# Order of the exponential and the transpose copy on ScalarE in the attention loop of a two-block transformer kernel

**Profile.** How to read it: one execution, slowest core, us unless ns; L and a number is a source line. 1 busy time by engine, 2 the same in 40 slices (tenths; PEclk the granted TensorE clock), 3 DMA queues, 4 the chain that set the end, 5 groups by cost and what they waited for, 6 DMA issues and landing times.

```text
span 1673.5 us, 20824 instructions
## 1 busy us (share of the span) xinstructions
PE 1584.4 (95%) x7854; PEld 1327.2 (79%) x7854; DVE 927.4 (55%) x1486; ACT 627.5 (37%) x869; POOL 31.7 (2%) x24
## 2 busy tenths in 40 slices
PE   5899999999998999999999899877999999999999
PEld 5788787888876788888887758876887788888887
DVE  6344475545444777777434767898755444444322
ACT  6241434332233444444324345552554333223211
POOL 0000000000000000000001000110000000000000
PEclk9999999999998999999999899998999999999999
DMA  6302221222222122222322212110102222222222
GB/s 234 136 36 101 73 73 51 101 101 100 100 76 101 45 103 96 96 95 99 123 108 104 91 36 100 51 51 26 51 27 76 76 100 100 100 100 97 104 101 75
DMA packets 24747, 147.06 MB, mean 88 GB/s; under 512 B 2499, under 2 KB 4931, under 8 KB 8172
## 3 DMA queue, kind: packets, MB, share of 16 engines
q1 hardware_dynamic: 24684, 146.21, 24.7%
HBM read 144.07 MB, written 2.13 MB: 87 GB/s over the span
## 4 chain that ended last, share of the span: by engine, by line
PE 83%; DVE 10%; ACT 4%; issue 2%; DMA 0%; DVEq 0%; SPq 0%; ACTq 0%
PE bank L1603 25%; PE bank L1605 25%; PE bank L1604 25%; PE bank L1715 2%; PE bank L1697 2%; ACT w_hi L564 2%; DVE w_lo L995 1%; PE bank L1921 1%; PE bank L1704 1%; DVE z L1445 1%; DVE sel L1388 1%; DVE st L1387 1%; PE bank L1952 1%; DVE z L1444 1%; DVE aT L1423 0%
## 5 line engine op out<-in xcount | busy, mean ns | idle before, releaser
L995 DVE TENSOR_TENSOR w_lo<-raw,w_hi 128x2048 fp32r<-128x2048 f32 x120 | 274.9, 2291 | 393.3 <-ACT w_hi L564 392.9
L1603 PE MATMUL bank<-h_hi,w_hi 128*128 128x512 f32 (+1 forms) x1200 | 476.7, 397 | 9.6 <-DVE h_lo L1064 8.6
L1605 PE MATMUL bank<-h_hi,w_lo 128*128 128x512 f32 (+1 forms) x1200 | 470.1, 392 | 0.0
L1604 PE MATMUL bank<-h_lo,w_hi 128*128 128x512 f32 (+1 forms) x1200 | 469.9, 392 | 0.0
L564 ACT ACTIVATE w_hi<-raw 128x2048 fp32r<-128x2048 f32 x129 | 246.3, 1909 | 354.1 <-PE bank L1605 351.9
L1603 PEld LDWEIGHTS bank<-h_hi,w_hi 128*128 128x128 f32 (+1 forms) x1200 | 226.2, 188 | 63.0 <-DVE h_lo L1064 8.5
L1605 PEld LDWEIGHTS bank<-h_hi,w_lo 128*128 128x128 f32 (+1 forms) x1200 | 226.2, 189 | 49.1
L1604 PEld LDWEIGHTS bank<-h_lo,w_hi 128*128 128x128 f32 (+1 forms) x1200 | 226.5, 189 | 47.4 <-issue 1.0
L1603 PE MATMUL bank<-a_hi,w_hi 128*128 128x512 f32 x352 | 136.9, 389 | 0.0
L1604 PE MATMUL bank<-a_lo,w_hi 128*128 128x512 f32 x352 | 136.9, 389 | 0.0
L1605 PE MATMUL bank<-a_hi,w_lo 128*128 128x512 f32 x352 | 136.9, 389 | 0.0
(11 more groups left out here) (267 smaller groups left out, 1982.0 us busy)
## 6 DMA issues: line engine op xcount, KB each, us to landing
raw<-weights SPq DMA_DIRECT2D x129, 1024.0 KB, 4.8
toep<-bias_scratch SPq DMA_DIRECT2D x8, 448.0 KB, 4.6
x<-xT SPq DMA_DIRECT2D x1, 2048.0 KB, 14.6
outT<-x SPq DMA_DIRECT2D x8, 256.0 KB, 4.4
memT<-memT SPq DMA_DIRECT2D x1, 1024.0 KB, 5.7
mem2T<-mem2T SPq DMA_DIRECT2D x1, 1024.0 KB, 5.5
masks_in<-masks SPq DMA_DIRECT2D x1, 512.0 KB, 3.0
vec<-vec SPq DMA_DIRECT2D x1, 140.5 KB, 5.6
```

Source lines behind the costliest of these rows:

```text
L995: nc.vector.tensor_tensor(w_lo[m % 2][:, :], raw[m % 2][:, :], w_hi[m % 2][:, :].bitcast(F32), ALU.subtract).then_inc(lo_ready, 1)
L1603: nc.tensor.matmul(o, lh, rh, start=first, stop=False)
L1604: nc.tensor.matmul(o, lh, rl, start=False, stop=False)
L1605: return nc.tensor.matmul(o, ll, rh, start=False, stop=last)
```

**Starting point.**

- time, median of 3 runs: 1675.25 us (1675.22 to 1675.56)
- profiled execution: time, span: 1675.25 us, 1673.5 us
- TensorE busy, matmul: 1584.4 us (95%)
- VectorE busy: 927.4 us (55%)
- ScalarE busy: 627.5 us (37%)
- chain that ended last: PE 83%, DVE 10%, ACT 4%
- attention stages: mem about 82 to 120 us, att about 176 to 286 us, mem_2 and sa about 1158 to 1260 us

**Task.**

```
s = q4 @ mk^T * scale              # or s + bias / mask, per head, per 128 queries
p = softmax(s)
o = p @ mv
...
x = x + rmsnorm(merged @ w_out[l], g_post_mix[l])
h = rmsnorm(x, g_pre_ffn[l])
u = causal_dwconv(h @ w_up[l], ffn_conv_w[l], ffn_conv_b[l])
f = (jax.nn.gelu(a) * g) @ w_down[l]
```

**Patch.** In ScalarE's step s of each attention loop, the exponential of unit s is issued ahead of the copy of the transposes of unit s-3, instead of behind it. Both keep their waits and their operands; the other engines' programs are as before.

```diff
                 for s in range(count + LAG):
-                    if s >= LAG:
-                        w = UNIT0[kind] + s - LAG
-                        keys = UNITS[w][3]
-                        ready(("T", w))
-                        if w >= 2:
-
-                            ready(("O", w - 2))
-                        frees(("T", w), nc.scalar.activation(
-                            tb[w % 2][:, 0:keys // P, :], B(("T", w))[:, 0:keys].rearrange("p (c t) -> p c t", t=P),
-                            ACT.Copy))
                     if s < count:
                         w = UNIT0[kind] + s
                         keys = UNITS[w][3]
...
                         nc.scalar.activation(rb[w % NLP][:, 0:keys], src, ACT.Exp, bias=mx[:, w % 8, 1:2],
                                              scale=MDH ** -0.5 if kind == "mem" else 1.0,
                                              accum_out=mx[:, w % 8, 2:3]).then_inc(exp_ready, 1)
+                    if s >= LAG:
+                        w = UNIT0[kind] + s - LAG
+                        keys = UNITS[w][3]
+                        ready(("T", w))
+                        if w >= 2:
+
+                            ready(("O", w - 2))
+                        frees(("T", w), nc.scalar.activation(
+                            tb[w % 2][:, 0:keys // P, :], B(("T", w))[:, 0:keys].rearrange("p (c t) -> p c t", t=P),
+                            ACT.Copy))
                     if between is not None:
                         between(s)
```

**Estimate beforehand.** The prediction took TensorE to bound the attention stages, so its stalls are lost for good. Losses of 0.7 us (first attention), 3.3 us (second) and 2.5 us (last two) made 6.5 us: 1681.5 us, range 1677.5 to 1687.

**After the run.** New time over old: 1.0065, so slower.

The kernel with the change takes 1687.9 us (median of 4 runs, 1687.13 to 1688.36) against 1675.4 us (1675.22 to 1679.87) before: ratio 1.0065, 95% interval 1.005 to 1.008. It is slower by about 11 us (0.0065 x 1675.25 = 10.9).

What follows compares the result with a forecast made beforehand.

Steps and rivals of the forecast that it cites:

- One stall, step by step: Around 253 to 255 us of the old trace: copy starts at about 254.29, value product at 255.1 instead of 254.30, 0.8 us lost.
- The first two stages: First and second attention: 0.7 us lost in the first, 3.3 us in the second from about four bursts of late maxima.
- The last loop: Last two attentions: 2.5 us lost; VectorE runs behind most of the time, and a burst costs TensorE only once.
- The sum: Whole kernel: the losses of all attentions together, 6.5 us, giving 1681.5 us.
- The single transpose bank: Attention loops: the next unit's transposes wait until ScalarE has copied the last unit out of the one bank.
- The other side: Attentions: shift gives VectorE slack, bursts melt into existing waits, 1.5 us left, 1676.8 us; chance 0.18 for within 0.2%.

**Why the prediction was right in direction and cause, and too small in size.**

**Main cause.** ScalarE works in program order. The change put the copy of the transposed exponentials, for which TensorE waits at once, behind an exponential that is needed only three steps later and that waits for VectorE's maximum. Where the maximum is late, the copy is late, and TensorE stands still: its waits for the copy at the transposes grew from 0.5 to 13.4 us, and the attention stages from 268.2 to 278.6 us. Of these 10.4 us 1.6 go with a lower granted clock in the last loop, as told below; the other 8.8 are most of the 0.65% (interval 0.5 to 0.8%, about 11 us) that was measured. With the exponential still ahead of the copy, but one step old so that its maximum was late less often, these waits were 1.6 us and the kernel took 1671.2 us, 0.39% less than before the change. The Trainium skill, "TensorE: Matmul & The Clock Gate", section "Architectural detail: the array is 16× 32×32, not 1× 128×128", calls ScalarE and VectorE strict FIFO; the trace agrees, with the copy starting at 259.41 us, right behind an exponential that had waited 3.04 us.

**One stall, step by step: right.** The prediction took a stretch of the old trace and worked out that behind the change the transposes would start at about 254.7 and the value product at 255.1 instead of 254.30, 0.8 us lost. In the trace after, shifted back by the exponential's start, they are at 254.70 and 255.09. The 0.39 us that it took for a copy of 256 keys does not stand in the rows that it names, which have one copy, of 384 keys in 0.47 us; the copy after took 0.36 us.

**The first two stages: nearly right.** The prediction gave 0.7 us for the first attention and four bursts of late maxima at 0.8 us, 3.3 us, for the second. Their stages grew by 0.6 and 4.3 us; with the change in the first block alone by 0.4 and 4.4 us, and the kernel by 0.32%. The 0.6 us is hardly more than the 0.5 us by which the first attention differs between two kernels that have it unchanged. In the second attention the waits for the copy come in five bursts, not four, which stand 0.37 to 1.9 us above the waits that were already there; 4.3 us over five is 0.86 us each, so the price of a burst was right and the count one short.

**The last loop: the step that missed.** The prediction gave it 2.5 us, on the ground that a burst costs TensorE once and that its shift against VectorE then softens the next late maximum. The loop grew by 5.5 us. Of these, 1.6 us came without the change too: with the change in the first block alone the loop, unchanged there, took 110.2 us instead of 108.6, at a mean granted clock of 0.94 in its last 31 us where before had 1.00. Against that kernel, whose clock in the loop was nearly that of the full change, the change cost about 3.9 us, so the term was 1.4 us too small. With the change in the second block alone the loop was 4.4 us longer than before, at a lower clock near its start (0.76 where before had 0.88). The shift did not last: VectorE waited for TensorE's scores five times in this loop (4.2 us), where it had waited twice before (1.8 us), so it caught up in between. That a late maximum after that is a new burst fits these waits, but no run tried it. Of seven waits for the copy four, 0.68 to 1.41 us each, were at transposes that had not waited before. These could not be found among TensorE's own waits in the old trace, since there the copy does not stand behind the exponential that waits; the 27 waits of ScalarE for the maximum were the better list.

**The sum.** 6.5 us were forecast; the stages grew by 10.4 us, 8.8 of them the change's by the comparison at like clock. Of the 2.3 us between, the last loop has 1.4 and the second attention 1.0. Two slips in the working change little: four bursts at 0.8 us are 3.2 us and not 3.3, and 1675.25 + 6.5 is 1681.75 and not 1681.5. The median of 1687.9 us lies 0.9 us above the stated range, whose top was 1687. By the ratio, 1.0065 x 1675.25 = 1686.1 us, it lies inside, near the top. Of the 12.5 us between the two profiled spans 8.8 are thus the change's and 1.6 go with the clock in the last loop; 1.9 us more were lost before the first attention begins, where nothing is changed and the mean granted clock was 0.92 instead of 0.96. Why the clock was lower in these stretches stays open.

**The single transpose bank: named, but not the point.** The prediction began with the one bank that must be copied out before the next transposes. With two such banks in the first block the second attention still took 3.6 us longer than before, instead of 4.3, since the value product needs the same copy.

**The other side did not come.** The prediction's rival was that bursts would melt into waits already there, leaving 1.5 us. In the last loop the waits did not melt: three old ones grew by 1.33 us together, and four new ones brought 4.13 us.

**What to carry to other kernels.**

In an engine that works in program order, what an operation waits for is also waited for by everything behind it: put what is needed soonest first, and let work with slack ask for data that is a step old. To price a new order, list the waits of the operation that moves ahead and look at what each of them will now hold up; the old waits of the engine that bounds the kernel do not show the stalls that a margin still hides. A further buffer helps little where the next consumer needs the same late result (0.7 of 4.3 us here).

**What the runs showed of the hardware that was not expected.**

Stretches that the change does not touch differ by one or two microseconds, at different granted clocks. The time up to the first scores, before and then after, in the busy time by stretch (us, busy us of each engine, granted clock, DMA share, GB/s):

```profile
0.00:75.70 75.70, 53.81 (x308) 47.07 (x309) 38.95 (x68) 37.40 (x53) 0.51 (x6) 0.96 0.46 164
```

```profile
0.00:77.60 77.60, 55.34 (x308) 47.54 (x309) 38.97 (x68) 37.39 (x53) 0.52 (x6) 0.92 0.46 163
```

The same 308 matmuls took 53.81 us busy at a mean granted clock of 0.96 and 55.34 us at 0.92, and the first scores came 1.9 us later, 1.5 us of it in that busy time. The kernel before, timed beside the experiments, ran between 1673.7 and 1681.1 us. Against that a change of some microseconds is seen more surely in the length of the stage that it touches than in one whole time, if the stages compared had the same clock.
